# Turning the gated attention output by transposing transfers instead of on TensorE

## The diff under test

Groups 0 to 14 are no longer turned by side tiles of four transposes each on TensorE and a copy on VectorE. After the four gated pieces of a group are written, SP issues one transposing transfer from `gat` into `gattnT`. The last group keeps its transposes on TensorE in the merge stage. VectorE's gate of group g waits for the transfer of group g-2, and the merge waits for the transfers of its stretch. `deal()` loses the "tr" item, so the order that it hands to the engines is worked out anew.

```diff
-SIDE_STEPS = {..., "zc": 8, "tr": 1}
-SIDE_MM = {..., "zc": 0.2155, "tr": 0.23}
-NSIDE = len(KQ_LATE) + 2 * NG - 1 + 4 + 4 * 16
+SIDE_STEPS = {..., "zc": 8}
+SIDE_MM = {..., "zc": 0.2155}
+NSIDE = len(KQ_LATE) + NG + 4 + 4 * 16
 # deal()
-    total_side = sum(...) + NG * (1.83 + 0.23)
+    total_side = sum(...) + NG * 1.83
-        if nx["tr"] < NG - 1 and all(("gate", nx["tr"], qb) in end for qb in range(4)) and ...:
-            return ("tr", nx["tr"])
...
                     if item[1] >= 2:
-                        need.append(("side", [...index of ("tr", item[1] - 2)...], 0) ...)
+                        need.append(("turned", item[1] - 2))
+            elif kind == "gate" and item[2] == 3:
+                end["turned", item[1]] = end[item] + 4.5
 # sync_program, after the turns of the first stage
+            for g in range(NG - 1):
+                s, h = GROUPS[g]
+                sp.wait_ge(s_gate, 4 * g + 4)
+                engine.dma_start_transpose(out=gattnT[:, h, s * 512:(s + 1) * 512].rearrange("p (a q) -> p a q", a=4),
+                                           in_=gat[g % 2].rearrange("p q e -> p (q e)")).then_inc(d_gturn[g % 2], 16)
 # tensor_program, side_step
-                elif x[0] == "tr":
-                    g = x[1]
-                    pe.wait_ge(s_gate, 4 * g + 4)
-                    for qb in range(4):
-                        mm = engine.transpose(bank_bf16(bk)[:, qb * 128:(qb + 1) * 128], gat[g % 2][:, qb, :], identb)
 # tensor_program, merge
-                            pe.wait_ge(s_out, max(side_at["tr", g] for g in range(NG - 1) if GROUPS[g][0] == t) + 1)
+                            last = max(g for g in range(NG - 1) if GROUPS[g][0] == t)
+                            for b in range(2):
+                                pe.wait_ge(d_gturn[b], 16 * len(range(b, last + 1, 2)))
 # vector_program, take_side
-                elif x[0] == "tr":
-                    s, h = GROUPS[x[1]]
-                    engine.tensor_copy(out=gattnT[:, h, s * 512:(s + 1) * 512], in_=bank_bf16(bk)[:, 0:512]).then_inc(s_out, 1)
 # vector_program, head_gate
-                    ve.wait_ge(s_full, side_at["tr", g - 2] + 1)
+                    ve.wait_ge(d_gturn[ob], 16 * (g // 2))
```

More of the change, by code:

```diff
@@ L151 @@
 MERGE_W = 20
-SIDE_STEPS = {"kq": 8, "z": 8, "halo": 2, "cc": 8, "cx": 8, "cb": 8, "zc": 8, "tr": 1}
-SIDE_MM = {"kq": 0.2155, "z": 0.228, "halo": 0.22, "cc": 0.2155, "cx": 0.2155, "cb": 0.2155, "zc": 0.2155, "tr": 0.23}
-NSIDE = len(KQ_LATE) + 2 * NG - 1 + 4 + 4 * 16
+SIDE_STEPS = {"kq": 8, "z": 8, "halo": 2, "cc": 8, "cx": 8, "cb": 8, "zc": 8}
+SIDE_MM = {"kq": 0.2155, "z": 0.228, "halo": 0.22, "cc": 0.2155, "cx": 0.2155, "cb": 0.2155, "zc": 0.2155}
+NSIDE = len(KQ_LATE) + NG + 4 + 4 * 16
 def deal():
@@ L185, in deal @@
     kq = [("kq", *x) for x in KQ_LATE]
-    nx = {"qk": 0, "av": 0, "exp": 0, "z": 0, "tr": 0, "mask": 0, "comb": 0, "w": 0, "conv": 0}
+    nx = {"qk": 0, "av": 0, "exp": 0, "z": 0, "mask": 0, "comb": 0, "w": 0, "conv": 0}
     avm = []
@@ L190, in deal @@
     banks = []
-    total_side = sum(SIDE_STEPS[x[0]] * SIDE_MM[x[0]] for x in kq + conv) + NG * (1.83 + 0.23)
+    total_side = sum(SIDE_STEPS[x[0]] * SIDE_MM[x[0]] for x in kq + conv) + NG * 1.83
     total_att = sum(ncols(n) for n in range(NU))
@@ L213, in side_pick @@
         g = UNITS[min(PIECES[min(nx["qk"], len(PIECES) - 1)][0], NU - 1)][0]
-        if nx["tr"] < NG - 1 and all(("gate", nx["tr"], qb) in end for qb in range(4)) and end["gate", nx["tr"], 3] <= now + 0.1:
-            return ("tr", nx["tr"])
         z = nx["z"]
@@ L237, in deal @@
         if (nx["qk"] == len(PIECES) and nx["av"] == len(PIECES) and not avm and len(sides) == NSIDE and cur is None
-                and not vec and not pool_q and nx["comb"] == 4 * NG and nx["tr"] == NG - 1):
+                and not vec and not pool_q and nx["comb"] == 4 * NG):
             break
@@ L411, in deal @@
                     need = [("full", item[1])]
-                    cost = {"tr": 0.43, "halo": 0.42}.get(x[0], 0.69)
+                    cost = {"halo": 0.42}.get(x[0], 0.69)
                     if x[0] in ("z", "zc"):
@@ L450, in deal @@
                     if item[1] >= 2:
-                        need.append(("side", [k for k, y in enumerate(sides) if y == ("tr", item[1] - 2)][0], 0)
-                                    if ("tr", item[1] - 2) in sides else ("none",))
+                        need.append(("turned", item[1] - 2))
                     t = when(*need)
@@ L780, in build_program @@
         s_rs = sem("head_norms")
+        d_gturn = [sem("gate_turned_%d" % i) for i in range(2)]
         s_gate = sem("heads_gated")
```

## The program it belongs to

```python
h = rms_norm(x, g_pre)                                   # x: (4, 4096, 1024)
q, k, v, z_a, cb, cc, cx, z_c, ga, gc = split(h @ w_in)
o = diff_attention(q, k, v, lam, slopes)                 # 4 heads, causal, ALiBi
    # p = softmax of two maps; a = p0 - lam * p1; o = a @ v, (S, 4 heads, 128)
o = rms_norm(o, subln_gain) * (1 - lam_init)
y_attn = (o.reshape(B, S, 512) * silu(z_a)) @ w_attn_o
u = causal_depthwise_conv(cc * cx, conv_w)
y_conv = ((cb * u) * silu(z_c)) @ w_conv_o
y = sigmoid(ga + b_a) * y_attn + sigmoid(gc + b_c) * y_conv
return x + rms_norm(y @ w_out, g_post)
```

## The kernel as it stood

| | |
|---|---|
| time, median of 3 (lowest to highest) | 772.08 us (770.72 to 772.18) |
| profiled execution's own time | 770.84 us |
| its span, slowest core | 769.3 us (8 cores: 766.4 to 769.3) |
| PE busy | 735.2 us (96%) |
| VectorE busy | 368.2 us (48%) |
| ScalarE busy | 439.6 us (57%) |
| GpSimd busy | 129.3 us (17%) |
| chain that ended last, share of TensorE | 90% |
| granted TensorE clock, mean | 0.997 |

### Its profile

How to read it: one execution, slowest core, us unless ns; L and a number is a source line. 1 busy time by engine, 2 the same in 40 slices (tenths; PEclk the granted TensorE clock), 3 DMA queues, 4 the chain that set the end, 5 groups by cost and what they waited for, 6 DMA issues and landing times.

```text
span 769.3 us, 16065 instructions; the slowest of 8 cores (766.4 to 769.3 us)
## 1 busy us (share of the span) xinstructions
PE 735.2 (96%) x5724; PEld 398.4 (52%) x5724; DVE 368.2 (48%) x833; ACT 439.6 (57%) x807; POOL 129.3 (17%) x159
## 2 busy tenths in 40 slices
PE   4799999999999999999999999999999999999996
PEld 1444444455566566666555766665444444444442
DVE  2764555222654837466564655646522222222435
ACT  2445554477777778787777877875222222222443
POOL 1100000100010200001000100101233323322673
PEclk9999999999999999999999999999999999999998
DMA  8979894731000101001010101001782222100696
GB/s 188 242 184 233 198 183 99 108 58 28 16 2 1 30 2 29 1 2 30 10 21 1 29 2 29 2 2 29 159 157 41 42 42 41 27 16 1 211 311 244
DMA packets 42080, 58.71 MB, mean 76 GB/s; under 512 B 25969, under 2 KB 26353, under 8 KB 41746
## 3 DMA queue, kind: packets, MB, share of 16 engines
q1 hardware_dynamic: 33794, 40.11, 19.3%
q0 software_dynamic: 8064, 17.31, 14.5%
q10 hardware_dynamic: 144, 0.26, 0.1%
HBM read 60.81 MB, written 8.39 MB: 90 GB/s over the span
## 4 chain that ended last, share of the span: by engine, by line
PE 90%; DMA 3%; DVE 2%; issue 2%; ACT 2%; DVEq 0%; POOL 0%; SPq 0%; ACTq 0%; POOLq 0%
PE psum L1033 16%; PE psum L1074 15%; PE psum L1118 14%; PE psum L966 10%; PE psum L1013 9%; PE psum L1152 7%; PE psum L1135 7%; PE psum L957 7%; PE psum L1057 4%; DMA arena<-w_wide 2%; ACT arena L1194 1%; DMA arena<-x_perm 1%; DMA arena<-arena 1%; PE psum L1069 1%; DVE arena L1417 0%
## 5 line engine op out<-in xcount | busy, mean ns | idle before, releaser
L1194 ACT ACTIVATE arena<-psum 128x256 bf16<-128x256 f32 (+2 forms) x504 | 280.3, 646 | 78.9 <-PE psum L1013 76.5
L1033 PE MATMUL psum<-arena 128*128 128x130 bf16 x2176 | 149.9, 220 | 2.8 <-DVE arena L1417 1.9
L1033 PEld LDWEIGHTS psum<-arena 128*128 128x128 bf16 x2176 | 131.3, 98 | 35.1 <-issue 17.2
L1074 PE MATMUL psum<-arena 128*128 128x512 bf16 x512 | 130.7, 380 | 4.0 <-DVE arena L1358 1.8
L1118 PE MATMUL psum<-arena 128*128 128x512 bf16 x512 | 115.9, 379 | 0.0
L1230 ACT ACTIVATE arena<-psum,arena 128x512 f32<-128x512 f32 x64 | 44.1, 688 | 120.3 <-PE psum L1118 120.3
L1503 DVE SCALAR_TENSOR_TENSOR arena<-arena,psum 128x512 f32<-128x512 f32 x64 | 43.7, 687 | 112.7 <-PE psum L1135 112.7
L966 PE MATMUL psum<-arena 128*128 128x512 bf16 x384 | 90.0, 379 | 0.2
L1013 PE MATMUL psum<-arena 64*128 64x512 bf16 (+3 forms) x640 | 85.6, 349 | 1.2 <-ACT arena L1185 0.8
L1118 PEld LDWEIGHTS psum<-arena 128*128 128x128 bf16 x512 | 50.0, 98 | 59.9
L1074 PEld LDWEIGHTS psum<-arena 128*128 128x128 bf16 x512 | 43.8, 97 | 61.7 <-issue 25.2
(11 more groups left out here) (93 smaller groups left out, 607.9 us busy)
## 6 DMA issues: line engine op xcount, KB each, us to landing
arena<-x_perm SPq DMA_DIRECT2D x48, 512.0 KB, 6.3
arena<-w_chunk POOLq DMA_DIRECT2D x42, 256.0 KB, 5.4
out_own<-arena SPq DMA_DIRECT2D x15, 512.0 KB, 4.0
arena<-w_y POOLq DMA_DIRECT2D x8, 256.0 KB, 6.9
arena<-wo_r POOLq DMA_DIRECT2D x1, 2048.0 KB, 21.4
arena<-w_wide POOLq DMA_DIRECT2D x4, 256.0 KB, 10.6
arena<-w_wide POOLq DMA_DIRECT2D x1, 1024.0 KB, 10.1
arena<-gpost SPq DMA_DIRECT2D x1, 512.0 KB, 5.9
```

What stands on the lines that cost most here:

```text
L1033: mm = engine.matmul(acc, lhsT=PT[n % NPT][:, 2 * kd + m, cb * 128:(cb + 1) * 128], rhs=V[:, kd * 16 + j, h, :], start=(opened.get(bk) != ...
L1074: mm = engine.matmul(bank(bk), lhsT=ring[w % NR][:, k, :], rhs=hTo[:, k, S_ORDER[t] * 512:(S_ORDER[t] + 1) * 512], start=(k == 0), stop=(k ...
L1194: ins = engine.activation(out=PT[n % NPT][:, a0:a1, c0 * 128:c1 * 128], in_=psum[:, a0:a1, c0 * 128:c1 * 128], func=AF.Exp, bias=bias, sca ...
```

## On the chip

The edit saved 0.57% of the run time.

| | before | after |
|---|---|---|
| median of 4 (lowest to highest) | 772.13 us (770.72 to 772.50) | 767.81 us (766.24 to 768.42) |
| ratio after to before, 95% interval | | 0.9943 [0.9931, 0.9955] |
| span of the profiled execution, slowest core | 769.3 us | 764.7 us |
| first score to first merge matmul, core 1 | 390.7 us | 386.6 us |
| first merge matmul to last output matmul, core 1 | 221.0 us | 221.0 us |

The kernel became faster by 0.57%, 4.3 us. On core 1 attention gives 4.1 us of the gain, and from the first merge matmul on nothing changed (221.0 us both).

What follows compares the result with a forecast made beforehand. TensorE was taken to set the pace in attention, busy 49 of every 50 us. 772.1 us less about 4.5 for the removed transposes, with the new order at 3 us either way, gave 767.6 us, between 763.0 and 773.5.

Steps and rivals of the forecast that it cites:

- The mis-sized term: Attention, TensorE: removing the 60 transposes takes away 4.1 to 6.4 us, about 4.5 us in the sum.
- nearly one for one: Attention: work taken off TensorE, busy 49 of every 50 us, should come off the end at nearly its full length.
- overlap of modelled ends: TensorE: part of the transposes' 5.8 us only overlaps tails of neighbouring matmuls; at 69 ns each, 60 are 4.1 us.
- The term without a price: Attention: 15 turns of the one shared side bank go away with the transposes; no separate size given.
- the 15 copies: Attention, VectorE: it loses 15 copies, said to be off the path; no gain counted.
- The order: Attention, 345 us: list schedule worked out anew without the item, unreadable from rows, put at 3 us either way.
- off the path as foretold: Attention: added transfers off the path; twice the size lands in 3.2 us, buffer needed two groups later, weights not held up.
- group 14's transfer: Start of the merge: the merge waits for this transfer, said to be issued more than a group earlier.
- a group take 21 us: Attention: a group takes some 21 us (345 us for 16); the gate needing its buffer comes two groups later.
- strongest case against itself: Attention: new order starves ScalarE or breaks score and product pairs, adding 7 us against 4.5 gained: 774.5 us; slower 0.16.

## Afterwards

### Why the prediction came true, and how far by its reasons

The time of 767.81 us is 0.2 us from the forecast of 767.6, and the direction is the one forecast. The cause was of the kind foretold, work taken off TensorE where it sets the pace, but the sum was made up of other parts.

Main cause. "Attention" here is the stretch from the first score to the first merge matmul; it went from 390.7 to 386.6 us. A group's "turn" is its four transposes on TensorE and the copy on VectorE that takes the result out. With the order of all engines held as it was, and only the turns taken out of it and done by transfers, attention shrank from 390.7 to 387.7 us and the kernel took 768.41 us against 771.7 us before: 3.0 of the 4.1 us that attention lost are the turns themselves. Of these, 1.8 us are the 60 transposes: with them alone put back on TensorE, without their copies, attention took 389.5 us. The other 1.2 us are the VectorE copies and the single side bank (the one PSUM bank that side tiles share) that the next tile waits for. The remaining 1.1 us (387.7 to 386.6) is the newly dealt order.

The mis-sized term. The prediction took the 60 transposes at 4.1 to 6.4 us, put 4.5 into its sum, and held that work taken off TensorE comes off the end "nearly one for one". They gave 1.8 us. Their slots are indeed about 3.4 us (0.22 to 0.24 us for each four), but half of it came back as waits: after eight of the fifteen turns TensorE reaches the next scores sooner, and there their second pair must wait until ScalarE has read the score banks, 1.5 us together. At one turn looked at closely the side tile behind the scores started 2.85 us after the scores before, with transposes 2.84 us. TensorE was busy for 49 of 50 us, yet it wasn't alone in setting the pace; ScalarE, busy for 40 of 50, sets it at those points. And of the 97 ns of busy time for each transpose (5.8 us for 60) a part was overlap of modelled ends, as the prediction said; the starts give 57 ns each.

The term without a price. The prediction names 15 turns of the shared side bank and gives them nothing, and it calls the 15 copies off the path. Together they are worth 1.2 us. A side tile here costs its matmuls and also the time until its bank is read, when the next tile is due. Which of the two, the copies' own time on VectorE or the hold of the bank, makes up how much of it is open; waits that name the copy are 0.8 us.

The order. The prediction set it at 3 us either way with an expected value of nothing. That size was about right, as far as three orders show: two other orders of the same work, from one constant of the dealing changed, gave attention of 383.9 and 389.4 us, and times of 764.33 and 770.30 us. Against the old order without the turns (387.7 us) the three are 3.8 us shorter, 1.1 shorter and 1.7 longer. So the fit to 0.2 us is luck: with the longest of these orders the same change would have measured no difference (ratio 0.9991 [0.9981, 1.0001]), and with the shortest the ratio would have been 0.9913 in place of 0.9943. The copies and the bank, and a new order that was on the good side, filled the gap that the oversized transposes left.

What was off the path as foretold. With each transfer done twice, attention stayed at 386.6 us. The median transfer lands in 2.4 us, the gate that needs the buffer comes two groups later, and the weights land in 5.1 us, 5.4 before. One reason was wrong: the prediction had group 14's transfer issued more than a group before the merge, and on the slowest core it was issued 1.0 us before the first merge matmul. No harm came of it: the merge reads those positions only in its third step, 14.8 us after the issue. Nor does a group take 21 us: attention's 390.7 us are 24 us for each of 16.

The other side. The prediction's strongest case against itself was a new order that starves ScalarE or breaks up runs, with 774.5 us (its terms add up to 774.6, which is outside its own range). None of the three orders dealt for the changed work was that bad; the worst took 770.30 us. Putting the turns into gaps of the order that was dealt without them did cost more, 778.62 us; 3.4 us of it are waits of side tiles for the turns' copies.

The Trainium skill, in "VectorE: DVE Perf Modes" (section "Rules for kernel authors"), advises TensorE for a 128x128 transpose where PSUM can take it, and the transposing transfer otherwise. The runs here point the other way for this place: the turn on TensorE cost 3.0 us in 15 groups at a fixed order, the transfer nothing that can be read.

What stays open: why the dealing comes to a shorter or a longer order. Between the two other orders attention differs by 5.5 us, of which 3.8 us are idle time of TensorE: products and side tiles waited 3.0 us in the shorter and 7.7 in the longer, mostly for VectorE, and the scores 2.9 and 1.8.

### What to carry to other kernels

When a change makes a scheduler deal a new order, measure the change in the old order first (drop the items from the finished lists): here the spread between neighbouring orders of the same work, 5.5 us, was larger than the whole effect. A slot freed on an engine that is busy 98% of the time can be worth less than its length, because the engine then meets its next wait for another engine sooner; here half was left. What can wait for microseconds (a buffer that is needed two groups later) is a candidate for a transfer, and a shared bank that it no longer passes through counts in the gain.

### What the runs showed of the hardware

Fifteen transposing transfers of 128x512 in bf16 from SBUF to SBUF occupied SP's queue for 1.19 us each and landed 2.4 us after issue (medians); done twice, they raised the DMA share from 0.14 to 0.18 and left attention at 386.6 us. Four transposes of 128x128 back to back put the next matmul 0.22 to 0.24 us later, about as long as the profile gives for one of them (219 ns). TensorE's busy time hides waits shorter than a matmul's modelled length: the same 640 scores, of 349 ns mean duration in both runs, were busy 85.9 us in one run and 87.0 in another, and the difference was waiting.
